# A triangular inverse on packed 64x64 diagonal blocks, with GpSimd's attention products in another order

## The diff under test

- `expanded` makes packed tiles of 128 partitions by 4 heads by 64 columns (P_C, P_B): the two 64x64 diagonal blocks of a head lie below one another, in the upper and lower 64 partitions. The masks shrink to the same form.
- At levels 4 and 5, `diagonal` makes for each head one 64x64 product in the first half of rows and columns and one in the second, both into one PSUM bank, instead of one 128x128 product. VectorE's and ScalarE's steps have 256 elements a partition instead of 512.
- `turn` makes transposes with the same function, as products with a 64x64 identity, and at level 5 for groups 0 and 1 only the first half.
- The full 128x128 solution W_S is put together from level 5's output and level 6's negated product; GpSimd sets its fourth quadrant to zero at the start of the layer.
- GpSimd multiplies the attention maps of tile 0 (four products) first, and the other eight behind the expansions for wave 1.

```diff
-    W_C = [[wk[j][:] for j in range(4)]] + ...
-    W_B = [[wk[4 + j][:] for j in range(4)], ...
+    W_S = wk[0:4]
+    P_C, P_B = packed((4, 5)), packed((6, 7))
+    P_Y = packed((8, 9, 10, 11))[::2]
+    W_V = [[of_wave(amap, w, j) for j in range(4)] for w in range(2)]
...
 GpSimd
-                expanded(pool, W_B[0][j], bc, j, 0, block_mask).then_inc(w_pool[j], 1)
-            for e, (c, quad) in enumerate(MAP_ORDER):
...
+                expanded(pool, P_B[j], bc, j, 0, block_mask).then_inc(w_pool[j], 1)
+            pool.wait_ge(w_pool[3], event("pool", 3, a, 0, "be"))
+            for j in range(4):
+                rows_of, cols_of = (SECOND, FIRST) if j < 2 else (FIRST, SECOND)
+                steps.settle(pool.memset(W_S[j][rows_of, :, cols_of], 0.0))
+            attended(range(2))
...
             spread_next(0)
+            attended(range(2, N_MAP))
...
 ScalarE
-                for lev in LEVELS[:-1]:
-                    for j in range(4):
-                        mm(j, f"t{lev}")
-                        act.activation(W_B[w][j].rearrange("p h c -> p (h c)"), ps[4 + j][:], ACT.Copy).then_inc(w_act[j], 1)
+                for j in range(4):
+                    mm(j, "t4")
+                    act.activation(P_B[j], turned_half(j, slice(0, P)), ACT.Copy).then_inc(w_act[j], 1)
+                for j in range(4):
+                    mm(j, "t5")
+                    if j < 2:
+                        act.activation(P_B[j][FIRST], turned_half(j, FIRST), ACT.Copy).then_inc(w_act[j], 1)
+                    else:
+                        act.activation(W_S[j][FIRST, :, FIRST], turned_half(j, FIRST), ACT.Copy)
+                        act.activation(W_S[j][SECOND, :, SECOND], turned_half(j, SECOND), ACT.Copy).then_inc(w_act[j], 1)
...
 VectorE
-                            ins = dve.tensor_tensor(W_Y[j][:], bank(j), per_head(level_mask[lev - LEVELS[0]]), ALU.mult)
+                            ins = dve.tensor_tensor(P_Y[j], half_bank(j), per_head(level_mask[lev - LEVELS[0]]), ALU.mult)
...
+                            ins = dve.tensor_scalar(W_S[j][rows_of, :, cols_of], half_bank(4 + j, rows_of), -1.0, None, ALU.mult)
+                        elif lev == LEVELS[1] and j < 2:
+                            dve.tensor_tensor(W_S[j][SECOND, :, SECOND], P_C[j][SECOND], half_bank(4 + j, SECOND), ALU.subtract)
+                            ins = dve.tensor_tensor(W_S[j][FIRST, :, FIRST], P_C[j][FIRST], half_bank(4 + j, FIRST), ALU.subtract)
+                        else:
+                            ins = dve.tensor_tensor(P_C[j], P_C[j], half_bank(4 + j), ALU.subtract)
...
 TensorE
+            def diagonal(bank, lhsT, rhs, halves_of=(FIRST, SECOND)):
+                for h in range(GROUP):
+                    for half in halves_of:
+                        ins = pe.matmul(ps[bank][half, h * HALF:(h + 1) * HALF], lhsT(half, h), rhs(half, h), start=True, stop=True)
...
-                        four(j, lambda h: amap[:, i + h], lambda h: W_C[w][j][:, h]).then_inc(w_mm[j], 1)
+                        diagonal(j, lambda half, h: amap[half, i + h, half], lambda half, h: P_C[j][half, h]).then_inc(w_mm[j], 1)
...
-                        ins = four(4 + j, lambda h: W_B[w][j][:, h], lambda h: W_Y[j][:, h])
+                        ins = diagonal(4 + j, lambda half, h: P_B[j][half, h], lambda half, h: P_Y[j][half, h])
...
-                        ins = pe.transpose(ps[4 + j][:, h * P:(h + 1) * P], W_C[w][j][:, h], ident[:])
+                    eye = lambda half, h: ident[half, half]
+                    if lev == LEVELS[-1] and j < 2:
+                        ins = diagonal(4 + j, lambda half, h: W_S[j][half, h, half], eye, (FIRST,))
+                    else:
+                        ins = diagonal(4 + j, lambda half, h: P_C[j][half, h], eye)
```

More of the change, by code:

```diff
@@ L47 @@
 LEVELS = (4, 5, 6)
-FIRST, SECOND = slice(0, P // 2), slice(P // 2, P)
+HALF = P // 2
+FIRST, SECOND = slice(0, HALF), slice(HALF, P)
 WAVES = 3
@@ L269, in build @@
     mod_first = [place(f"mod_first{i}", [P, MOD_TILES, D], at=at) for i, at in enumerate(mod_at)]
[L271 to L274, removed]
+    dn_const = place("dn_const", [P, 6 * HALF], at=region_m + 8 * KB)
+    level_mask = [dn_const[:, HALF * i:HALF * i + HALF] for i in range(2)]
+    block_mask = dn_const[:, 2 * HALF:3 * HALF]
+    neg_ident, above, below = (dn_const[:, HALF * i:HALF * i + HALF].bitcast(BF16) for i in (3, 4, 5))
     cc = place("cc", [P, 2, BLK, 32], at=region_m)
@@ L291, in build @@
     wk = [place(f"wk{i}", [P, GROUP, P], at=at) for i, at in enumerate(wk_at)]
+    W_S = wk[0:4]
+    packed = lambda slots: [wk[s][:].rearrange("p (u h) c -> p u (h c)", u=2)[:, u].rearrange("p (h c) -> p h c", h=GROUP)
+                            for s in slots for u in range(2)]
+    P_C, P_B = packed((4, 5)), packed((6, 7))
     W_Y = wk[8:12]
+    P_Y = packed((8, 9, 10, 11))[::2]
     decay_ring = wk[8:11]
@@ L469, in of_wave @@
         return maps[:, i:i + GROUP]
-    W_C = [[wk[j][:] for j in range(4)]] + [[of_wave(amap, w, j) for j in range(4)] for w in range(2)]
-    W_B = [[wk[4 + j][:] for j in range(4)], [wk[4 + j][:] for j in (0, 1)] + [wk[j][:] for j in (2, 3)],
-           [wk[4 + j][:] for j in (0, 1)] + [of_wave(amap, 0, j) for j in (2, 3)]]
+    W_V = [[of_wave(amap, w, j) for j in range(4)] for w in range(2)]
     first_sq = att[:, 0:HEADS]
@@ L477, in build @@
     OUT_ORDER = (2, 3, 0, 1)
-    def solved(w, j):
-        return (W_B if j >= 2 else W_C)[w][j]
     EVENTS = {
@@ L506, in per_head @@
     def per_head(ap):
-        return ap.rearrange("p (o c) -> p o c", o=1).to_broadcast([P, GROUP, P])
+        return ap.rearrange("p (o c) -> p o c", o=1).to_broadcast([P, GROUP, HALF])
     def heads_of(quad):
@@ L517, in expanded @@
         part, m = (0, i) if i < 32 else (1, i - 16)
-        src = compact[:, part, :, m:m + GROUP].rearrange("p i (h o) -> p h o i", o=1).to_broadcast([P, GROUP, P // BLK, BLK])
-        mask = block_mask.rearrange("p (o b i) -> p o b i", o=1, i=BLK).to_broadcast([P, GROUP, P // BLK, BLK])
+        src = compact[:, part, :, m:m + GROUP].rearrange("p i (h o) -> p h o i", o=1).to_broadcast([P, GROUP, HALF // BLK, BLK])
+        mask = block_mask.rearrange("p (o b i) -> p o b i", o=1, i=BLK).to_broadcast([P, GROUP, HALF // BLK, BLK])
         return eng.tensor_tensor(tile.rearrange("p h (b i) -> p h b i", i=BLK), src, mask, ALU.mult)
@@ L732, in delta_net, with attended @@
             for j in range(4):
-                expanded(pool, W_B[0][j], bc, j, 0, block_mask).then_inc(w_pool[j], 1)
-            for e, (c, quad) in enumerate(MAP_ORDER):
[L736 to L740, removed]
+                expanded(pool, P_B[j], bc, j, 0, block_mask).then_inc(w_pool[j], 1)
[3 more added lines that the diff above has]
+                steps.settle(pool.memset(W_S[j][rows_of, :, cols_of], 0.0))
+            def attended(maps):
+                for e in maps:
+                    c, quad = MAP_ORDER[e]
+                    pool.wait_ge(kq_copied, N_MAP * a + e + 1)
+                    for d in range(2):
+                        i = map_at(wave_of(c, d), d, quad)
+                        pool.wait_ge(decay_exp, N_DECAY * a + 2 * (N_MAP + e) + d + 1)
+                        pool.tensor_tensor(att[:, i:i + GROUP], att[:, i:i + GROUP], kq_copy[e][:], ALU.mult).then_inc(att_done, 1)
+            attended(range(2))
             def scaled_values(j, w, dst):
@@ L747, in spread_next @@
             def spread_next(w):
-                for j in range(4):
[L749 to L753, removed]
+                for compact, tiles in ((cc, P_C), (bc, P_B)):
+                    for j in range(4):
+                        mm(j, w, "z6")
+                        expanded(pool, tiles[j], compact, j, w + 1, block_mask).then_inc(w_pool[j], 1)
             for j in range(4):
@@ L1048, in mm, with turned_half @@
                     act.wait_ge(w_mm[j], event("mm", j, a, w, name))
-                for lev in LEVELS[:-1]:
-                    for j in range(4):
-                        mm(j, f"t{lev}")
-                        act.activation(W_B[w][j].rearrange("p h c -> p (h c)"), ps[4 + j][:], ACT.Copy).then_inc(w_act[j], 1)
+                def turned_half(j, rows_of):
+                    return ps[4 + j][rows_of, 0:GROUP * HALF].rearrange("p (h c) -> p h c", h=GROUP)
+                for j in range(4):
+                    mm(j, "t4")
+                    act.activation(P_B[j], turned_half(j, slice(0, P)), ACT.Copy).then_inc(w_act[j], 1)
+                for j in range(4):
+                    mm(j, "t5")
[4 more added lines that the diff above has]
+                        act.activation(W_S[j][SECOND, :, SECOND], turned_half(j, SECOND), ACT.Copy).then_inc(w_act[j], 1)
                 for j in range(4 if w else 0):
@@ L1501, in delta_net @@
             for j in range(4):
-                expanded(dve, W_C[0][j], cc, j, 0, ps[7][:, 0:P]).then_inc(w_dve[j], 1)
```

(57 more changed lines are left out.)

## The computation

```
lmat = jnp.where(strict, jnp.einsum('nbhid,nbhjd->nbhij', kb, k) * decay, 0.0)
amat = lmat + jnp.eye(CHUNK, dtype=F32)
rhs = jnp.concatenate([v * beta[..., None], kb * jnp.exp(gcum)[..., None]], axis=-1)
sol = lax.linalg.triangular_solve(amat, rhs, left_side=True, lower=True, unit_diagonal=True)
...
attn = jnp.einsum('nbhid,nbhjd->nbhij', q, k) * decay
def step(s, xs):
    u_i, w_i, attn_i, qg_i, kd_i, gl_i = xs
    v_new = u_i - jnp.einsum('bhcd,bhde->bhce', w_i, s)
    o = jnp.einsum('bhcd,bhde->bhce', qg_i, s) + jnp.einsum('bhij,bhje->bhie', attn_i, v_new)
    s = s * gl_i[..., None, None] + jnp.einsum('bhcd,bhce->bhde', kd_i, v_new)
    return s, o
```

## The kernel as it stood

| what | before |
|---|---|
| time, median of 3 runs (lowest to highest) | 3374.56 us (3374.05 to 3378.11) |
| time of the profiled execution, its span | 3373.96 us, 3372.1 us |
| mean granted TensorE clock | 0.982 |
| TensorE busy, instructions | 3216.7 us (95%), 17956 |
| VectorE busy, instructions | 2492.9 us (74%), 4217 |
| ScalarE busy, instructions | 1346.5 us (40%), 2398 |
| GpSimd busy, instructions | 277.0 us (8%), 373 |
| TensorE busy in 576 to 586 us | 10.00 of 10.00 us |
| TensorE busy in 586 to 601 us | 14.95 of 15.00 us |
| TensorE busy in 601 to 612 us | 11.00 of 11.00 us |
| first DeltaNet inverse, first product of wave 0 and of wave 1 | 565.63 us, 601.58 us |

### Its profile

How to read it: one execution, slowest core, us unless ns; L and a number is a source line. 1 busy time by engine, 2 the same in 40 slices (tenths; PEclk the granted TensorE clock), 3 DMA queues, 4 the chain that set the end, 5 groups by cost and what they waited for, 6 DMA issues and landing times.

```text
span 3372.1 us, 50038 instructions
## 1 busy us (share of the span) xinstructions
PE 3216.7 (95%) x17956; PEld 2998.1 (89%) x17956; DVE 2492.9 (74%) x4217; ACT 1346.5 (40%) x2398; POOL 277.0 (8%) x373
## 2 busy tenths in 40 slices
PE   7999898989999999899999999999999999899997
PEld 7899898979999998868999998899999898888997
DVE  7888976667887885567887887788788886666444
ACT  2333556243334334354334333433433365533332
POOL 1000004510000000000000000000000000640000
PEclk9999999999999999999999999999999999999999
DMA  7555310044544553214553554355445431013331
GB/s 292 218 198 211 142 71 1 26 163 187 205 181 187 218 205 136 102 41 185 204 219 142 207 218 160 147 198 216 181 187 208 160 129 52 26 48 134 120 122 75
DMA packets 66032, 515.99 MB, mean 153 GB/s; under 512 B 8144, under 2 KB 16336, under 8 KB 18048
## 3 DMA queue, kind: packets, MB, share of 16 engines
q1 hardware_dynamic: 60512, 493.12, 38.0%
q0 software_dynamic: 5408, 21.37, 1.7%
HBM read 509.65 MB, written 4.82 MB: 153 GB/s over the span
## 4 chain that ended last, share of the span: by engine, by line
PE 87%; DVE 7%; ACT 2%; issue 1%; DMA 1%; SPq 0%; POOL 0%; DVEq 0%; POOLq 0%; ACTq 0%
PE bank L1774 76%; PE bank L1964 5%; DVE xhat L1359 1%; DMA mod_raw<-mod_w 1%; DVE x L1363 1%; PE bank L1970 1%; PE bank L2072 1%; DVE split_lo L1209 1%; PE bank L1915 1%; DVE mod_junk L434 1%; PE bank L1822 0%; DVE xS_lo L1302 0%; PE bank L1826 0%; DVE blocks L1478 0%; PE bank L1823 0%
## 5 line engine op out<-in xcount | busy, mean ns | idle before, releaser
L1774 PE MATMUL bank<-xS_hi,split_hi 128*128 128x386 f32 (+2 forms) x3280 | 1120.2, 342 | 13.5 <-DVE gate_n L1325 10.2
L1774 PE MATMUL bank<-xS_hi,split_lo 128*128 128x386 f32 (+2 forms) x3280 | 1111.0, 339 | 0.0
L1774 PE MATMUL bank<-xS_lo,split_hi 128*128 128x386 f32 (+2 forms) x3280 | 1109.8, 338 | 0.0
L1209 DVE TENSOR_TENSOR split_lo<-raw,split_hi 128x1024 fp32r<-128x1024 f32 x644 | 778.7, 1217 | 263.2 <-ACT split_hi L835 263.2
L835 ACT ACTIVATE split_hi<-raw 128x1024 fp32r<-128x1024 f32 x644 | 652.6, 1051 | 490.0 <-DMA raw<-ffn_w 347.8
L434 DVE SCALAR_TENSOR_TENSOR mod_junk<-mod_raw,cond 128x1024 f32<-128x1024 f32 x536 | 655.7, 1223 | 62.7 <-DVE mod_junk L434 36.1
L1774 PEld LDWEIGHTS bank<-xS_hi,split_hi 128*128 128x128 f32 (+1 forms) x3280 | 617.4, 188 | 28.8 <-DVE split_lo L1209 10.6
L1774 PEld LDWEIGHTS bank<-xS_lo,split_hi 128*128 128x128 f32 (+1 forms) x3280 | 618.5, 189 | 9.9 <-issue 0.4
L1774 PEld LDWEIGHTS bank<-xS_hi,split_lo 128*128 128x128 f32 (+1 forms) x3280 | 618.6, 189 | 1.0
L1774 PE MATMUL bank<-split_hi,hid_hi 128*128 128x512 f32 x1056 | 413.2, 391 | 1.6 <-DVE hid_lo L1337 1.6
L1774 PE MATMUL bank<-split_lo,hid_hi 128*128 128x512 f32 x1056 | 412.9, 391 | 0.0
(11 more groups left out here) (277 smaller groups left out, 3209.2 us busy)
## 6 DMA issues: line engine op xcount, KB each, us to landing
raw<-ffn_w SPq DMA_DIRECT2D x176, 1536.0 KB, 7.6
mod_raw<-mod_w SPq DMA_DIRECT2D x134, 1024.0 KB, 4.8
raw<-a_in_w SPq DMA_DIRECT2D x20, 1536.0 KB, 6.4
gate_bc<-gate_dram POOLq DMA_DIRECT2D x12, 1024.0 KB, 5.3
raw<-b_in_w SPq DMA_DIRECT2D x8, 1536.0 KB, 6.3
raw<-a_out_w SPq DMA_DIRECT2D x4, 1536.0 KB, 8.1
mod_first<-mod_w SPq DMA_DIRECT2D x5, 1024.0 KB, 21.9
mod_first<-mod_rows SPq DMA_DIRECT2D x5, 1024.0 KB, 23.9
```

The lines of the kernel that those rows point to most:

```text
L1209: dve.tensor_tensor(split_lo[:, unit.slot, q, 0:w], raw[:, unit.slot, q, 0:w], f32(split_hi[:, unit.slot, q, 0:w]), ALU.subtract).then_inc ...
L1774: ins = pe.matmul(out, lhsT, rhs, start=start and i == 0, stop=stop and i == 2)
```

## Expected

TensorE was taken to bound the six inverses: groups -5.4, level-4 transposes +0.4, level-5 -0.3 and level-6 -0.6 give -5.9 us a wave, -35 for six. Forecast 3339 us, 3320 to 3382 eight times in ten.

## On the chip

Change in run time: -1.4%.

The kernel takes 3327.81 us (median of 4 runs, 3325.31 to 3332.85) instead of 3374.68: a ratio of 0.9861, 95% interval 0.9844 to 0.9878. It is 46.9 us faster, and the profiled executions differ by 48.4 us of span.

What follows compares the result with a forecast made beforehand.

Steps and rivals of the forecast that it cites:

- TensorE bounds the inverses: Six triangular inverses, three waves in each of two layers: nearly all matrix products, with VectorE, ScalarE and GpSimd waiting for TensorE.
- VectorE's steps of 0.42 us: Levels 4 and 5 of the inverse: VectorE's halved steps, about 0.42 us each, stay under TensorE's 0.55 a group.
- The size of a group: Sixteen groups a wave: eight 64x64 products overlap and take 0.55 us instead of 0.89, -5.4 us a wave.
- the level-4 transposes: Level 4 of each inverse: four transposes become full products, 0.55 us instead of 0.44 each, +0.4 us a wave.
- the end of the inverse: Level-5 transposes, -0.3 us a wave, and four level-6 groups at 0.46 instead of 0.60 us, -0.6 a wave.
- The strongest way to the other side: Packed groups: halves writing one PSUM bank do not overlap, +2.1 us a wave, 3387 us; slower by any way 0.19.
- The price that the forecast put on missing overlap: Inverse without overlap: groups stay at 0.92 us and level-4 transposes become twice as dear, +2.1 us a wave.
- The rest of GpSimd's order costs nothing: GpSimd's order, apart from the eight later attention products, was taken to add no time.
- The eight later attention products: GpSimd's products, 1.3 us each, fit into wave 1's inverse ahead of their readers.

## Looking back

### Why the prediction was right in its direction and mechanism, and short in two terms

The forecast was 3339 us, 35 us less than before; the measured median was 3327.81, 46.9 us less and inside the stated range of 3320 to 3382.

**The main cause: 64x64 products in different halves of TensorE's rows and columns run at the same time.** A packed group (8 products, 16 records, since an fp32 product stands as two) took 0.478 us, where a group of four full products took 0.89 before. With all eight products put into the same half, the group took 0.94 us at full clock, the inverse of the third wave 23.75 us instead of 14.38 (22.85 before the change), and the kernel 3411.18 us. So without overlap the packing would have lost time, though VectorE's and ScalarE's steps stay halved; it is TensorE's overlap that pays. The three inverses got 9.2, 6.7 and 8.5 us shorter in the first layer and 8.9, 6.8 and 8.5 in the second, 48.6 us together, which accounts for the 46.9.

**That TensorE bounds the inverses** was right in the main: after the change it was busy through the whole of the first wave's inverse. In the second and third it waited 0.26 and 0.21 us for VectorE to add up the output of the wave before, a wait that the forecast did not have, and in the second it stood still for another 1.57 us (last section). VectorE's steps of 0.42 us stand against TensorE's 0.478 a group, which leaves little room: by these numbers, which no run went on to try, a group under 0.42 us would have VectorE as its limit.

**The size of a group was the first mis-sized term.** The forecast read the overlap from the attention layer's scores, four records of 384 columns that take 0.92 us where 1.37 was the price one behind the other, and took 0.55 us for a group, between half and two thirds of 0.92. The packed group took about half, 0.478. The two thirds came from reading a whole span as a rate. Two of the four score records start together, and the other two 0.43 us later:

```profile
1451.95 0.59 PE L2202 MATMUL bank<-kT,qT 64*128 64x384 f32 x2
1452.38 0.49 PE L2202 MATMUL bank<-kT,qT 64*128 64x384 f32 x2
```

So the two halves ran side by side there already; 0.92 us is the time until the last record ends, not the time from one product to the next. The term is 1.2 us a wave for the 16 groups of levels 4 and 5, and 0.3 for the level-4 transposes.

**The second was the end of the inverse.** The forecast priced each level-6 product at 0.46 us and each level-5 transpose between them at 0.46 or 0.55, one behind the other: 3.9 us a wave. But the level-6 product reads the second half's rows and the transpose that follows it begins in the first's, and the trace shows them interleaved: in the third wave the first such transpose starts at 636.76 us, while the records of the level-6 product ahead of it start from 636.47 to 636.93. The stretch has 86 records in 2.73 us (636.68 to 639.41), 31.7 ns each, so its 80 records take some 2.5 us. Together the two terms make about 2.8 us, a little more than the 2.6 by which the third wave (-8.5 us) beat the -5.9 forecast; the wait for VectorE took some back.

**The strongest way to the other side did not come.** It was that both halves write one PSUM bank and so cannot overlap, 3387 us. The scores could not tell, since their two halves write a bank each. The Trainium skill's "TensorEngine Tiling (Array Packing)", Gotcha 1: PSUM Pressure, says that different row tiles cannot access the same PSUM bank simultaneously. The trace does not agree for this layout: the halves write the upper and the lower 64 partitions of one bank, and a record takes 29.9 ns there against 58.8 without alternation. The price that the forecast put on missing overlap was +2.1 us a wave (its own terms add up to 2.2); with all products in one half it was +0.9 us at full clock, and the first wave of each layer, at a granted clock of 0.53, lost another 14 us, which the forecast left out.

**"The rest of GpSimd's order costs nothing" was right for the new order and missed what the order is for.** The eight later attention products did fit: they ran from 590.72 to 600.60 us, within the second wave's inverse. With the change but GpSimd's old order, twelve attention products first, the kernel took 3342.69 us: TensorE then waits 6.1 us a layer for the scaled values, at a falling clock. In the kernel before, the new order alone made no difference (3375.98 against 3376.42 us). The old order was free only while the inverse was long. The order removes no work; it keeps about 13 of the 47 us from being lost (the old order's gain over the kernel before is 33.7 us).

### What to carry to other kernels

Where a matrix is block-diagonal with blocks of 64, let products in different halves of the rows and columns alternate: here that halved their time even within one PSUM bank, and it was lost step by step as runs of one half grew from two products (29.9 ns a record) to four (37.8) and eight (47.9). When a stage on the bound engine gets much shorter, look for the engine that fed it with time to spare: its order of work, free before, may set the end of the next wait. Compare stages at the same granted clock before judging a rate; an idle stretch can cost again in the stretch behind it (behind the 6.1 us wait, 64 records took 10.03 us instead of 7.61).

### What the runs showed of the hardware that was not expected

**Lookahead between halves.** A record of one half can start while earlier ones of the other half have not: with four products of one half in a row, records of the next step, in the first half, start at 633.21 and 633.31 us, those ahead of them in the program, in the second half, at 633.26 and 633.32. With 57 ns a record, a model in which about 2.7 records of a half may stand waiting or running while the next ones go to the other half was fitted to runs of four (0.605 us a group) and then foretold runs of eight (0.76; measured 0.767). Runs of two lose nothing (0.478). It is a model: no run shows what holds the records. The Trainium skill's "TensorE: Matmul & The Clock Gate", Part 3: Packing small matmuls, says that matmuls start and end strictly in program order; the starts in the trace with four in a row do not agree across halves.

**The clock stayed low under back-to-back products of one half.** Ahead of wave 0 TensorE has gaps (6.94 us busy of 13.0 at a granted clock of 0.74 in the run with all products in one half). In wave 0 of that run it was then busy without a break at 0.53, near the lower level of 1.2 GHz, and took 32.59 us; waves 1 and 2, which follow full 128x128 products at 1.00, ran the same records at 1.00, near 18.65 us. The run with eight in a row did the same (26.63 us at 0.50, 15.20 at 1.00). The changed kernel comes out of the same gaps (6.53 us busy of 13.0 at 0.74), and its wave 0 had 0.83 up to 576 us and 1.00 from there on; with four in a row it was 0.75 from 568 to 573 us and then 1.00. So products that alternate also came with a better clock there, but what raises it cannot be told from these runs.

**A gap behind an instruction fetch.** In wave 1 TensorE stands still for 1.57 us in the first layer and 1.55 us in the second, and waits for nothing that the profile shows. No such gap stands in the waves before the change, and it is absent too in the runs with four, with eight and with all products of one half in a row, whose records come more slowly, but for 0.3 us in the second layer with four. The DMA records show what stands beside it: a fetch of 16 KB of instructions runs from 596.56 to 597.48 us, and the gap from 597.42 to 598.99; in the second layer the fetch runs from 2914.25 to 2915.13 us, and the gap from 2914.99 to 2916.54. With two products of one half in a row and with GpSimd's old order the gaps are there too, and every one of them, the 0.3 us included, ends 1.3 to 1.6 us after such a fetch has landed. The queue of these fetches has 71 in the kernel before and 81 after, beside 1248 more records and as many more weight loads. That points to instructions that arrive late where records come at 30 ns, but no run changed this; other fetches pass without a gap (629.71 us, in wave 2). The two gaps are 3.1 us that the change left.
